# Branch merge and output product of a decoder layer in one stage of 256-token blocks

### What is the reference?

```python
proj = h @ w_in                        # 1024 -> 5120: mixer inputs and 3 x 1024 gate logits
gates = sigmoid(gate_logits.reshape(b, s, 3, d) + b_gate)
merged = gates[:, :, 0] * (y_a @ w_br[0])
merged = merged + gates[:, :, 1] * (y_b @ w_br[1])
merged = merged + gates[:, :, 2] * (y_c @ w_br[2])
mix = merged @ w_o                     # 1024 -> 1024
h2 = layer_norm(2 ** 0.25 * h + mix, ln_mix_g, ln_mix_b)
logits = h2 @ w_router                 # 1024 -> 16
```

### What does the change do?

The stages `merge_branches` and `mix_out` become one, `merge_and_mix`. It works in eight blocks of 256 tokens. The merged rows stay in SBUF in high and low parts, in two buffers, and `mergedT` goes. In block `t` TensorE alternates between the merge of block `t` and the output product of block `t - 1`. The third addition of the merge and the low part of the merged rows are GpSimd's. The raw weights `w_br` and `w_o` are copied from DRAM to a scratch in DRAM at the start of the gates and local mixers, on SyncE's queue; in the new stage they are loaded from there into the buffer of their low part, and split in place. The body of `merge_and_mix`, cut by its semaphores and by the helpers that work as before on the new buffers:

```diff
@@ -519,6 +520,8 @@
                 sp.dma_start(b_row[:], sg_bb.partition_broadcast(P)).then_inc(small_loaded, 16)
                 sp.dma_start(cw[:], conv_w).then_inc(small_loaded, 16)
                 load_conv(0)
+                for raw, copy in copies:
+                    sp.dma_start(copy, raw).then_inc(copied, 16)
                 for t in range(TT):
                     sp.sem_inc(stored[t], 16)
                 for q in range(TT):
...
-def merge_branches(nc, sem, projT, yT, w_br, w_raw, w_loaded, mergedT, w_o, w_o_raw, w_o_loaded):
-def mix_out(nc, sem, mergedT, w_raw, w_loaded, h_dram, ln_g, ln_b, w_router, h2_dram, logits, ident):
+def merge_and_mix(nc, sem, projT, yT, w_br_dram, w_o_dram, h_dram, ln_g, ln_b, w_router, h2_dram, logits, ident):
...
     B = 3
     KB = W // P
+    BT = 256
+    NB = S // BT
+    GR = 4
+    HR = 4
+    PART = 2 * P
+    POOL_KS = KT // 2
     rows_of = lambda i: slice(i * KB, (i + 1) * KB)
+    part_of = lambda x: slice(x * PART, (x + 1) * PART)
     sem.phase()
     with ExitStack() as ctx:
         sb = lambda n, s, dt=F32: ctx.enter_context(nc.sbuf_tensor(n, s, dt))
         ps = lambda n, s, dt=F32: ctx.enter_context(nc.psum_tensor(n, s, dt))
+        w_br = sb("mm_w_br", [P, B * KB, 2, D], F32R)
+        w_o = sb("mm_w_o", [P, KT, 2, D], F32R)
...
+        gate = sb("mm_gate", [P, GR, B, BT])
+        m_hi = sb("mm_m_hi", [P, 2, KT, BT], F32R)
+        m_lo = sb("mm_m_lo", [P, 2, KT, BT], F32R)
...
+        acc = ps("mm_acc", [P, 2, 4, BT])
+        out = ps("mm_out", [P, 2, NT])
+        tp = ps("mm_tp", [P, 4, P])
...
         with nc.Block() as block:
             @block.sync
             def _(sp):
+                def load_y(t):
+                    if t > 0:
+                        sp.wait_ge(merge_done, KT * t)
+                    for i in range(B):
+                        sp.dma_start(f32(y_lo[:, rows_of(i)]), yT[:, rows_of(i), t * BT:(t + 1) * BT]
+                                     ).then_inc(y_loaded[i], 16)
+                def load_gate(n):
+                    if n >= NB * KT:
+                        return
+                    if n >= GR:
+                        sp.wait_ge(m_split, n - GR + 1)
+                    t, m = divmod(n, KT)
+                    sp.dma_start(gate[:, n % GR], gates_dram[m, :, :, t * BT:(t + 1) * BT]
+                                 ).then_inc(gate_loaded[n % GR], 16)
...
+                def load_w_br(x):
+                    sp.dma_start(f32(w_br[:, :, 1, part_of(x)]), w_br_dram[:, :, part_of(x)]).then_inc(w_br_loaded[x], 16)
+                load_y(0)
+                load_w_br(0)
+                load_gate(0)
+                load_w_br(1)
+                load_gate(1)
+                load_gate(2)
+                load_w_br(2)
+                load_gate(3)
+                load_w_br(3)
+                sp.wait_ge(consts, 2)
+                sp.dma_start(h2_t[TILES], h[:, HR - 1]).then_inc(pad_stored, 16)
+                for t in range(NB + 1):
+                    a = 2 * (t - 1)
+                    for m in range(KT):
+                        if t < NB:
+                            load_gate(KT * t + m + GR)
+                        if t == 0:
+                            sp.dma_start(f32(w_o[:, m, 1]), w_o_dram[:, m]).then_inc(w_o_loaded[m], 16)
+                        if m == 1:
+                            store_h2(a - 2)
+                        if m == 2 and t < NB:
+                            load_h(2 * t)
+                        if m == 5:
+                            store_h2(a - 1)
+                    if t + 1 < NB:
+                        load_y(t + 1)
+                    if t == 0:
                         sp.dma_start(g_row[:], ln_g.partition_broadcast(P)).then_inc(rows_loaded, 16)
                         sp.dma_start(b_row[:], ln_b.partition_broadcast(P)).then_inc(rows_loaded, 16)
                         sp.dma_start(wr[:], w_router).then_inc(rows_loaded, 16)
+                    if t < NB:
+                        load_h(2 * t + 1)
+                store_h2(TILES - 2)
+                store_h2(TILES - 1)
...
             @block.gpsimd
             def _(pool):
+                def add_third(n):
+                    pool.wait_ge(added, n + 1)
+                    nc.gpsimd.tensor_tensor(gate[:, n % GR, 0], gate[:, n % GR, 0], gate[:, n % GR, 2], ALU.add
+                                            ).then_inc(summed, 1)
+                def merged_low(n):
+                    t, m = divmod(n, KT)
+                    pool.wait_ge(m_high, n + 1)
+                    nc.gpsimd.tensor_tensor(m_lo[:, t % 2, m], gate[:, n % GR, 0], f32(m_hi[:, t % 2, m]),
+                                            ALU.subtract).then_inc(m_split, 1)
...
+                for t in range(NB + 1):
+                    a = 2 * (t - 1)
+                    if t >= 2:
+                        rstd(a - 1)
+                    for m in range(KT):
+                        n = KT * t + m
+                        if t < NB:
+                            add_third(n)
+                            if m > 0:
+                                merged_low(n - 1)
+                        if m == 0 and t == 1:
+                            pool.wait_ge(rows_loaded, 48)
+                        if m == 1 and t >= 2:
+                            affine(a - 1)
+                        if m == 4 and t >= 1:
+                            rstd(a)
+                        if m == 5 and t >= 1:
+                            affine(a)
+                    if t < NB:
+                        merged_low(KT * t + KT - 1)
+                    if t == 0:
+                        for k in range(POOL_KS, KT):
+                            pool.wait_ge(w_o_high, k + 1)
+                            nc.gpsimd.tensor_tensor(w_o[:, k, 1], f32(w_o[:, k, 1]), f32(w_o[:, k, 0]), ALU.subtract
+                                                    ).then_inc(w_o_low_pool, 1)
+                rstd(TILES - 1)
+                affine(TILES - 1)
             @block.scalar
             def _(act):
+                def y_highs(t):
+                    if t > 0:
+                        act.wait_ge(merge_done, KT * t)
+                    for i in range(B):
+                        act.wait_ge(y_loaded[i], 16 * (t + 1))
+                        nc.scalar.copy(y_hi[:, rows_of(i)], f32(y_lo[:, rows_of(i)])).then_inc(y_high, 1)
+                def merged_high(n):
+                    t, m = divmod(n, KT)
+                    act.wait_ge(summed, n + 1)
+                    if t >= 2:
+                        act.wait_ge(mix_done, 4 * (t - 1))
+                    nc.scalar.copy(m_hi[:, t % 2, m], gate[:, n % GR, 0]).then_inc(m_high, 1)
...
+                y_highs(0)
+                for x in range(D // PART):
+                    act.wait_ge(w_br_loaded[x], 16)
+                    nc.scalar.copy(w_br[:, :, 0, part_of(x)], f32(w_br[:, :, 1, part_of(x)])).then_inc(w_br_high, 1)
+                for t in range(NB + 1):
+                    a = 2 * (t - 1)
+                    for m in range(KT):
+                        if t < NB:
+                            merged_high(KT * t + m)
+                        if t == 0:
+                            act.wait_ge(w_o_loaded[m], 16)
+                            nc.scalar.copy(w_o[:, m, 0], f32(w_o[:, m, 1])).then_inc(w_o_high, 1)
+                        if m == 3:
+                            copy_turned(a - 1, 0)
+                            copy_turned(a - 1, 1)
+                    copy_turned(a, 0)
+                    if t + 1 < NB:
+                        y_highs(t + 1)
+                    copy_turned(a, 1)
...
             @block.vector
             def _(dve):
+                def y_low(t):
+                    for i in range(B):
+                        r = rows_of(i)
+                        dve.wait_ge(y_high, B * t + i + 1)
+                        nc.vector.tensor_tensor(y_lo[:, r], f32(y_lo[:, r]), f32(y_hi[:, r]), ALU.subtract
+                                                ).then_inc(y_split, 1)
+                def gate_products(n):
+                    dve.wait_ge(gate_loaded[n % GR], 16 * (n // GR + 1))
+                    dve.wait_ge(merge_done, n + 1)
+                    for i in range(B):
+                        nc.vector.tensor_tensor(gate[:, n % GR, i], acc[:, n % 2, i], gate[:, n % GR, i], ALU.mult
+                                                ).then_inc(gated, 1)
+                    dve.wait_ge(gated, B * n + 2)
+                    nc.vector.tensor_tensor(gate[:, n % GR, 0], gate[:, n % GR, 0], gate[:, n % GR, 1], ALU.add
+                                            ).then_inc(added, 1)
...
+                def branch_low(x):
+                    dve.wait_ge(w_br_high, x + 1)
+                    nc.vector.tensor_tensor(w_br[:, :, 1, part_of(x)], f32(w_br[:, :, 1, part_of(x)]),
+                                            f32(w_br[:, :, 0, part_of(x)]), ALU.subtract).then_inc(w_br_split, 1)
```

(200 more changed lines are left out.)

247 lines of the change are left out of this document (62 added, 185 removed).

### Where does the old version spend its time?

How to read it: one execution, slowest core, us unless ns; L and a number is a source line. 1 busy time by engine, 2 the same in 40 slices (tenths; PEclk the granted TensorE clock), 3 DMA queues, 4 the chain that set the end, 5 groups by cost and what they waited for, 6 DMA issues and landing times. The chain is left out here.

```text
span 2090.8 us, 25189 instructions
## 1 busy us (share of the span) xinstructions
PE 1862.8 (89%) x8520; PEld 1484.5 (71%) x8521; DVE 823.4 (39%) x1230; ACT 502.5 (24%) x754; POOL 572.2 (27%) x529
## 2 busy tenths in 40 slices
PE   3799999969999999999999958858999449999996
PEld 3588888858778778878787846647888436766673
DVE  6710101012323246656666647655333302333232
ACT  1222222232333234444444420002111001101110
POOL 5612333322232211111111000003444322433443
PEclk9899999989999999999999979979999669999998
DMA  6546666656465542223121078884333561524410
GB/s 228 194 152 221 219 210 216 217 190 231 165 232 196 183 142 66 87 78 97 61 85 58 28 241 255 265 247 142 121 119 102 194 262 40 202 90 172 171 48 31
DMA packets 137372, 327.07 MB, mean 156 GB/s; under 512 B 17744, under 2 KB 42960, under 8 KB 127440
## 3 DMA queue, kind: packets, MB, share of 16 engines
q1 hardware_dynamic: 118880, 242.11, 34.4%
q0 software_dynamic: 18416, 83.96, 11.9%
HBM read 196.91 MB, written 130.69 MB: 157 GB/s over the span
## 5 line engine op out<-in xcount | busy, mean ns | idle before, releaser
L60 DVE TENSOR_TENSOR w_lo<-w_raw,w_hi 128x1024 fp32r<-128x1024 f32 x40 | 66.4, 1660 | 432.3 <-ACT w_hi L54 393.5
L68 PE MATMUL np_acc<-hT_hi,w_hi 128*128 128x512 f32 (+1 forms) x512 | 203.3, 397 | 4.4 <-DVE hT_lo L327 3.4
L1086 DVE TENSOR_TENSOR_SCAN at_s<-at_s 128x512 f32<-128x512 f32 (+3 forms) x160 | 175.1, 1095 | 70.7 <-POOL at_s L897 40.8
L69 PE MATMUL np_acc<-hT_lo,w_hi 128*128 128x512 f32 (+1 forms) x512 | 201.9, 394 | 0.0
L70 PE MATMUL np_acc<-hT_hi,w_lo 128*128 128x512 f32 (+1 forms) x512 | 201.8, 394 | 0.0
L68 PE MATMUL gm_acc<-hT_hi,w_hi 128*128 128x512 f32 x384 | 154.2, 402 | 15.9 <-ACTq L610 15.9
L68 PE MATMUL at_acc<-hT_hi,w_hi 128*128 128x512 f32 x384 | 152.2, 396 | 5.8 <-PEq L488 5.8
L70 PE MATMUL at_acc<-hT_hi,w_lo 128*128 128x512 f32 x384 | 151.7, 395 | 0.0
L69 PE MATMUL at_acc<-hT_lo,w_hi 128*128 128x512 f32 x384 | 151.5, 395 | 0.0
L69 PE MATMUL gm_acc<-hT_lo,w_hi 128*128 128x512 f32 x384 | 150.9, 393 | 0.0
L70 PE MATMUL gm_acc<-hT_hi,w_lo 128*128 128x512 f32 x384 | 150.7, 392 | 0.0
(11 more groups left out here) (205 smaller groups left out, 3586.7 us busy)
## 6 DMA issues: line engine op xcount, KB each, us to landing
ex_split_scratch<-ps_pair POOLq DMA_DIRECT2D x32, 1024.0 KB, 5.4
gu_w<-ex_split_scratch SPq DMA_DIRECT2D x32, 1024.0 KB, 9.3
mb_gate<-projT_scratch SPq DMA_DIRECT2D x36, 768.0 KB, 8.0
w_raw<-w_in_in SPq DMA_DIRECT2D x40, 512.0 KB, 4.6
ps_raw<-gu_w_in POOLq DMA_DIRECT2D x32, 512.0 KB, 6.1
projT_scratch<-np_out SPq DMA_DIRECT2D x64, 256.0 KB, 2.5
projT_scratch<-gm_out SPq DMA_DIRECT2D x48, 256.0 KB, 2.7
projT_scratch<-at_out SPq DMA_DIRECT2D x48, 256.0 KB, 2.4
```

What stands on the lines that cost most here:

```text
L68: nc.tensor.matmul(out, w_hi[:, b, w], hT_hi[:, k, x], start=k == 0, stop=False)
L69: nc.tensor.matmul(out, w_hi[:, b, w], hT_lo[:, k, x], start=False, stop=False)
L1086: nc.vector.tensor_tensor_scan(x, x, x, start, ALU.mult, ALU.min).then_inc(scanned, 1)
```

### How fast was the old version?

| | before |
|---|---|
| time, median of 3 runs | 2093.98 us |
| profiled execution: its own time | 2092.35 us |
| profiled execution: span | 2090.8 us |
| mean granted TensorE clock | 0.953 |
| TensorE matmul busy | 1862.8 us (89%) |
| VectorE busy | 823.4 us (39%) |
| ScalarE busy | 502.5 us (24%) |
| GpSimd busy | 572.2 us (27%) |
| read from HBM / written | 196.91 MB / 130.69 MB |

### What happened to the run time?

The edit cost 4.9% of the run time.

The changed kernel takes 2197.34 us (median of 4 runs, 2193.03 to 2200.21) against 2094.27 us before (the median of four runs, one more than in the table above): 103 us more, a ratio of 1.0492 with a 95% interval of [1.0476, 1.0507]. It is slower, by far more than the runs of either kernel differ among themselves.

What follows compares the result with a forecast made beforehand. TensorE was taken to bound the kernel where the change acts, except at stage starts and behind VectorE. Idle time -25.5, clock about -10, smaller matmuls +5 and early copy +2 gave about -28 us: 2066 us, range 2045 to 2085.

Steps and rivals of the forecast that it cites:

- TensorE bounds the stage once the waits are gone: Merged stage: TensorE bounds it except at stage starts and where VectorE holds it back; output product about 218 us, merge 138.
- the smaller matmuls cost little: Merge: 1152 matmuls of 256 columns replace 576 of 512, 138 us against 133 us, so 5 us more.
- TensorE waits 18 us at the stage's start: Start of the merged stage: 18 us of TensorE idle time stay.
- The first block of 256 tokens leaves a wait of about 22 us: First merged block: 17 us of matmuls against 7.3 MB taking 18 us, then splits; 22 us idle, lower clock behind it.
- TensorE's idle time of 65.5 us falls to 40: Merge and output product: idle 22.9 us ahead, 19.7 within, 22.9 between; falls to 40 us, a gain of 25.5 us.
- The sum: Whole kernel: idle time -25.5, clock about -10, smaller matmuls +5, early copy +2; together about -28 us.
- Without a drained engine between the stages the clock recovers, -10 us: Merge and second stage's start: the drained engine no longer lowers the clock, about -10 us.
- The early copy, +2 us: Queue bringing the mixers' rows: copy moves 7.3 MB, TensorE has some 30 us of work before needing them; +2 us.
- this way to a slower kernel: Copy beside the presplit stream: rows held 60 us, 30 uncovered, longer first block adds 10, giving 2106 us; slower 0.04.

### Why was the prediction wrong?

The kernel was forecast at 2066 us and took 2197.34 us, 103 us slower than before. The main cause is the order of the loads in SyncE's program within the merged stage. With the output weights loaded ahead of the gates the changed kernel took 2152.83 us (-44.5), and with the next block's rows loaded ahead of the last gates 2147.11 us (-50.2). The rest is the copy of the raw weights within DRAM, placed at the start of the gates and local mixers: in fourteen pieces in the attention stage it gave 2181.61 us (-15.7). The three gains sum to 110 us; all three edits together took 2079.23 us, 118 us less than the changed kernel and 0.74% less than the kernel before.

- **TensorE bounds the stage once the waits are gone, and the smaller matmuls cost little: right.** 256-column matmuls were put at 0.12 us each, 5 us more in all. In the changed kernel they follow each other by 0.12 us at full clock. With the waits gone a block takes 44.5 us, against 27.4 us of output product and 17.2 us of merge in the forecast (two tiles of 13.70 us, an eighth of 138 us).
- **TensorE waits 18 us at the stage's start: near.** It waited 20.6 us.
- **The first block of 256 tokens leaves a wait of about 22 us: mis-sized, and this was the first step that failed.** It was priced by bytes: 7.3 MB of output weights and gates at 402 GB/s, and the splits. The wait ahead of the second block was 57.8 us. Each of the eight loads of output weights was issued behind a gate load that waited for merged rows, and ScalarE makes merged rows only when the weights before have landed. So one 0.5 MB load of weights was in flight per turn of 9.4 us, while the DMA share was 0.52. That ring can be read from the diff alone: follow each engine's program in order and ask for each load what its issue waits for. With all eight issued at once the longest wait was 15.2 us, in an execution 13 to 17 us shorter than that kernel's others.
- **TensorE's idle time of 65.5 us falls to 40 (18 at the start and 22 behind the first block): failed.** The sum had no term for the later blocks. Their rows are loaded into a single buffer, which is free at the end of the block's merge, but the issue came 8.3 us after that, behind gate loads that waited for GpSimd. TensorE waited 33.2 us in all ahead of six blocks. In the changed kernel the merge's three waits sum to 123.2 us (91.0 + 20.6 + 11.6).
- **Without a drained engine between the stages the clock recovers, -10 us: failed with it.** Each wait for new rows was followed by a stretch at 1.2 GHz, where 256-column matmuls follow each other by 0.22 us. The mean clock of the stage was 0.85, and 0.91 before. With the rows loaded sooner it was 1.00 in the middle of the stage. TensorE's busy time in the stage was 386 us, and 374 us with all three edits. "TensorE: Matmul & The Clock Gate" in the Trainium skill (Part 1) has the array's clock gated by how busy TensorE has been recently; this trace agrees, 0.53 in 480 to 490 us, where it did nothing, against 1.00 at 460 to 470 us.
- **The early copy, +2 us, since TensorE has some 30 us of work before it needs what the copy delays: failed.** It cost 21 us. TensorE had 29 us of work behind the issue of the copies (447.4 to 476.5 us), so that part was right. But a load that ScalarE needs (`gm_uT`, 0.5 MB) landed 31.7 us after its issue, at 482.4 us, and the work that follows from it let TensorE go on only at 493.2 us. The prediction did name this way to a slower kernel, rows held back by 60 us of which 30 are uncovered, but gave it 2 us in the sum. A place behind the copy in the same queue is not needed for it: with the copies on ScalarE's queue the kernel took 2204.67 us, 32 KB of bias on SyncE's queue took 26.5 us, and SyncE was held for 16.8 us in the issue of one load. There the copies also began 7 us sooner. "DMA: Bandwidth & Descriptors" in the Trainium skill (Issuing engines are not separate DMA queues) says that DMAs started by different engines run on the same 16 DMA engines and interleave; the run agrees in that another queue did not free the loads. How small loads came to wait for nearly the whole copy was not tried apart, and stays open.
- **Left over.** Even with all three edits the gain is 15 us and not 28. TensorE's waits in the merge are then 38.6 us (19.7 + 10.5 + 8.4), so 40 us of idle time was about right for a kernel without the ring and the late rows. But TensorE also waits 5.8 us for GpSimd's scaled rows at the stage's end, a term that the sum lacked, and the 10 us of restored clock hardly came: the mean clock from the attention's end to the logits is 0.93, and was 0.91 before, as the first 92 us stand at 0.72 and 0.83.

### What carries over to other kernels?

When stages are merged, price the first block by the order in which each queue can issue its loads, and not by bytes alone: write down for every load what its issue waits for, and look for a ring through another engine's program. A load that waits for a free buffer must not stand behind loads that wait for something later. Put a bulk copy where the DMA engines have room (a share of 0.27 in the attention stage at 800 to 900 us) and in pieces; here that gave back 15.7 us, though place and pieces were not tried apart. At the start of a stage it held up loads that all engines wait for, from either of the two queues tried.

### What did the runs show of the hardware that was not expected?

VectorE's addition of two SBUF tiles of 256 columns took 0.41 us alone, but 2.67 us where GpSimd scaled a tile beside it, in the same changed kernel. The three products that read PSUM took 1.07 us beside GpSimd's next operation (1536.47 to 1538.93), and 1.09 us elsewhere. VectorE first, GpSimd below:

```profile
1505.54 0.41 DVE L1406 TENSOR_TENSOR mm_gate<-mm_gate 128x256 f32<-128x256 f32 x1
...
1534.00 2.67 DVE L1406 TENSOR_TENSOR mm_gate<-mm_gate 128x256 f32<-128x256 f32 x1
1536.60 1.07 DVE L1403 TENSOR_TENSOR mm_gate<-mm_acc,mm_gate 128x256 f32<-128x256 f32 x3
```

```profile
1533.99 2.40 POOL L1307 TENSOR_TENSOR mm_h<-mm_h,mm_g 128x1024 f32<-128x1024 f32 x1
```

The addition ends with GpSimd's operation, 0.3 us behind it (1536.67 against 1536.39). "SBUF — State Buffer" in the Trainium skill (SBUF: two separate sides) describes the port pair that the two engines share as an exclusive lock held for the whole instruction, also against a VectorE operation with two SBUF inputs when the GpSimd one reads SBUF; this trace agrees, with the two ends 0.28 us apart. Once the rows were loaded sooner it did not set the time, as TensorE was then never idle from 1400 to 1600 us.

Also unexpected was that an issue itself can take long. With the copies on ScalarE's queue, SyncE's issue of the 0.5 MB load of `gm_conv_u` took 16.76 us, where it took 0.43 us in the changed kernel.
